# Final stage of a hybrid GLA and mixture-of-experts layer: sixteen row gathers issued ahead of the roots, VectorE sums reordered against its norms

### What is the reference?

```python
D_MODEL, SEQ, N_EXPERTS, TOP_K_IN_GROUP = 1024, 1024, 16, 2
def rms_norm(x, gain):
    y = x * lax.rsqrt(jnp.mean(x * x, axis=-1, keepdims=True) + NORM_EPS)
    return y * gain
def reference(...):
    h = x
    ...                                   # mixer and memory attention
    h = h + concatenate([mix, mem_o]) @ w_out
    # every token goes to two experts of 16, weighted by its gates
    h = h + hierarchical_moe(rms_norm(h, ffn_norm), ...)
    return rms_norm(h, final_norm)
```

### Which lines change?

GpSimd issues all sixteen gathers first, in the same order; then the roots of tiles 0 to 3 in one instruction of four columns, and then those of tiles 4 to 7 one by one. VectorE sums tiles 0 to 5, then does two norms, and from there alternates one tile's sum with two norms; the norms of tiles 6 and 7 come last. ScalarE and SyncE are as before, and no transfer or pass over a tile is added or dropped.

```diff
@@ block.gpsimd
-            def norm_of(t):
-                pool.wait_ge(f_meansq, t + 1)
-                pool.tensor_tensor(f_inv[:, t:t + 1], f_mean[:, t:t + 1], minus_half[:, 0:1], ALU.pow).then_inc(f_rstd, 1)
-
-            AHEAD = 3
-            for t in range(TILES + AHEAD):
-                if t < TILES:
-                    gather_y(t, 0)
-                if t >= AHEAD:
-                    norm_of(t - AHEAD)
-                if t < TILES:
-                    gather_y(t, 1)
+            def norms_of(t, n):
+                pool.wait_ge(f_meansq, t + n)
+                pool.tensor_tensor(f_inv[:, t:t + n], f_mean[:, t:t + n], minus_half[:, 0:n], ALU.pow).then_inc(f_rstd, n)
+
+            for t in range(TILES):
+                for choice in range(2):
+                    gather_y(t, choice)
+            norms_of(0, 4)
+            for t in range(4, TILES):
+                norms_of(t, 1)
@@ block.vector
-            for t in range(TILES + 1):
-                if t < TILES:
-                    sum_tile(t)
-                if t > 0:
-                    norm_out(t - 1)
+            LEAD = 6
+            for t in range(TILES):
+                sum_tile(t)
+                if t >= LEAD - 1:
+                    for n in range(2):
+                        norm_out(2 * (t - LEAD + 1) + n)
+            for t in range(2 * (TILES - LEAD + 1), TILES):
+                norm_out(t)
```

### Where does the old version spend its time?

One profiled execution on the slowest core, in us unless ns is written; L12 is line 12 of the kernel. 1 busy time (PEld: TensorE's weight loads), 2 busy tenths in 40 slices (PEclk: granted clock), 3 DMA queues, 4 the chain that ended last, 5 costly groups with the idle time before them and its releaser, 6 DMA issues. The chain is left out here.

```text
span 875.0 us, 12959 instructions
## 1 busy us (share of the span) xinstructions
PE 778.2 (89%) x4030; PEld 633.3 (72%) x4031; DVE 454.3 (52%) x723; ACT 373.0 (43%) x624; POOL 213.7 (24%) x317
## 2 busy tenths in 40 slices
PE   5899999999999989999999998928999999999600
PEld 4798776799999877767767765416888888788500
DVE  5801333211114364465465462683967799664267
ACT  6703366513114363433333331404866688553122
POOL 2440000100002343354344320012222123111083
PEclk9999999999999989999999999857999999999955
DMA  8421110121210340312622513275997799966287
GB/s 312 149 53 49 49 49 18 37 55 37 55 50 18 108 182 1 121 43 78 229 78 80 169 60 133 96 246 189 377 403 255 291 399 402 371 239 243 112 296 279
DMA packets 61339, 140.24 MB, mean 160 GB/s; under 512 B 3760, under 2 KB 23248, under 8 KB 61296
## 3 DMA queue, kind: packets, MB, share of 16 engines
q1 hardware_dynamic: 51168, 104.41, 33.9%
q0 software_dynamic: 6528, 22.16, 7.6%
q10 hardware_dynamic: 3600, 13.11, 3.7%
HBM read 106.11 MB, written 33.55 MB: 160 GB/s over the span
## 5 line engine op out<-in xcount | busy, mean ns | idle before, releaser
L1990 PE MATMUL bank<-weight_parts,rowsT_parts 128*128 (+1 forms) x576 | 144.3, 400 | 2.3 <-DVE rowsT_parts L1570 1.4
L1691 PE MATMUL bank<-weight_pieces,xT_parts 128*128 128x384 f32 (+1 forms) x768 | 136.3, 337 | 0.6 <-DVE xT_parts L1164 0.5
L1691 PEld LDWEIGHTS bank<-weight_pieces,xT_parts 128*128 128x128 f32 x768 | 134.6, 188 | 1.2 <-DVE xT_parts L1164 0.8
L1990 PEld LDWEIGHTS bank<-weight_parts,rowsT_parts 128*128 128x128 f32 x576 | 107.7, 191 | 25.7 <-issue 2.0
L1858 PE MATMUL bank<-weight_ring,region_a 128*128 128x512 f32 x256 | 123.1, 613 | 2.0 <-DVE region_a L1272 1.2
L1691 PE MATMUL bank<-xT_parts,weight_pieces 128*128 128x512 f32 x480 | 114.7, 397 | 1.9 <-ACT activations L871 1.9
L1691 PEld LDWEIGHTS bank<-xT_parts,weight_pieces 128*128 128x128 f32 x480 | 90.3, 190 | 25.2 <-issue 6.6
L1565 DVE TENSOR_TENSOR weight_parts<-staging,weight_parts x43 | 98.5, 2290 | 17.5 <-ACT weight_parts L1071 17.0
L1169 DVE TENSOR_TENSOR weight_pieces<-work,weight_pieces 128x1024 fp32r<-128x1024 f32 (+2 forms) x30 | 33.1, 1104 | 114.7 <-ACT weight_pieces L864 114.6
L1071 ACT ACTIVATE weight_parts<-staging x43 | 82.6, 1921 | 6.2 <-issue 4.2
L1858 PEld LDWEIGHTS bank<-weight_ring,region_a 128*128 128x128 f32 x256 | 46.5, 195 | 43.6 <-issue 42.6
(11 more groups left out here) (239 smaller groups left out, 1083.8 us busy)
## 6 DMA issues: line engine op xcount, KB each, us to landing
staging<-in_w_up SPq DMA_DIRECT2D x28, 1024.0 KB, 9.9
staging<-in_w_down SPq DMA_DIRECT2D x15, 1024.0 KB, 9.7
y_rows<-zeros SPq DMA_DIRECT2D x8, 1024.0 KB, 7.5
y_rows<-region_a ACTq DMA_DIRECT2D x12, 512.0 KB, 6.9
y_rows<-work ACTq DMA_DIRECT2D x12, 512.0 KB, 5.7
work<-in_gla_w_in SPq DMA_DIRECT2D x10, 512.0 KB, 3.6
work<-in_gla_w_in SPq DMA_DIRECT2D x12, 384.0 KB, 3.2
activations<-in_x SPq DMA_DIRECT2D x8, 512.0 KB, 8.3
```

The lines of the kernel that those rows point to most:

```text
L1691: ins = pe.matmul(o, stationary, moving, start=(k0 + k == 0 and a + c == 0), stop=(k0 + k == KD - 1 and a == 1))
L1990: ins = pe.matmul(psum[2 + 4 * u][:, :], rowsT[u][:, a, p * KD // 2 + k, :], slot_of(p, b, slice(k * 2 * FF, (k + 1) * 2 * FF), e), start= ...
```

### What were the times without the change?

| | |
|---|---|
| Time, median of 3 runs | 877.16 us (871.87 to 879.14) |
| Time of the profiled execution | 876.73 us |
| Its span in the trace | 875.0 us |
| First gather issued / last VectorE pass ends / end of span | 830.68 / 871.45 / 875.0 us |
| Gathers: DMA_INDIRECT on GpSimd, 16 | 937 / 955 / 1866 ns (min, median, max); issue to landing 4.4 / 5.5 / 8.3 us |
| Output stores: 7 of 512 KB, 2 of 256 KB | median 4.9 us and 2.1 us from issue to landing |
| DMA from 828 to 875 us | 13.11 MB, of which the gathers' queue 8.39 MB and the output's queue 4.19 MB |

### What did the forecast say?

VectorE and the DMA engines bind the last 44 us almost equally. Tile 5's sums end near 854, 15.6 us more end VectorE near 869.8, then 3.55 plus 0.5 us: gain about 1.2 us, 875.9 us, within 871.5 and 880.0.

### What happened to the run time?

Change in run time: -0.43%.

The changed kernel takes 874.01 us (median of 20 runs, 868.1 to 878.1), the one before 877.33 us (20 runs, 871.87 to 881.82). The ratio is 0.9957, with a 95% interval of 0.9941 to 0.9974: a small gain. The profiled execution took 873.89 us, its span is 872.1 us. The prediction had 875.9 us within 871.5 and 880.0.

A forecast was written before the change was run, and what follows sets the result against it.

The forecast's parts named there:

- the last root hidden: End of the last 44 us: the last root hides behind norms 4 to 6; the wait there was 0.97 us.
- the stores out of the gathers' way: Last 44 us: gathers no longer share the DMA engines with output stores, which start some 11 us later.
- VectorE and the DMA engines bind almost equally: Last 44 us: VectorE's 24 passes fill some 31 us, so no order wins more than about 5 us, 0.6%.
- gathers run at 362 GB/s: Gathers alone: a tile's 1.05 MB takes 2.9 us, so tile 5 lands near 851.5 and its sums end near 854.
- the forecast's own counter-case: Gather issues, stretched to 1.58 us plus gaps while VectorE is busy, delay the first root; end some 4 us later, near 881.
- VectorE needs 18.3 us: From tile 5's sum: sums end near 854, then 15.6 us of norms and sums, so VectorE ends near 869.8.
- 0.5 us of added backlog of stores: After VectorE's last pass: the last four tiles, handed over within 5 us, add 0.5 us to the 3.55 us to the end.

The follow-up runs named there:

- the first sum held: The changed kernel, but VectorE's first sum waits until the gathers of tile 7 have landed; measured 894.15 us (one run).

### Why was the prediction right, and which of its terms were off?

**The outcome.** The change takes 877.33 us to 874.01 us, ratio 0.9957 (0.9941 to 0.9974); twelve more runs gave 0.9965 (0.9941 to 0.9988). The forecast was 875.9 us, a gain of 1.2 us or 0.1%, with 93% for a change of under 1%. The sign and the range held, and so did the mechanism in the main: the last root hidden, the stores out of the gathers' way. The size was forecast too small against the medians. For the last stage alone the traces give 1.4 us, close to the forecast, but two errors that cancel had a part in that, as shown below, so the closeness is partly luck.

**The main cause.** VectorE spends less time waiting in the last stage, above all for the last root. From its first to its last pass it took 36.3 and 37.1 us in two traces of the kernel before, and 34.8 and 36.0 us in two of the changed one; its idle time in there fell from 6.0 and 6.9 to 4.5 and 5.6 us, while its passes take 30.3 us before and 30.4 us after. In the means of two traces each the stage is 1.4 us shorter:

- 0.97 us is the wait for the last root. In the old order VectorE stands 0.97 us in front of the last norm, in both traces; in the new one norms 4 to 6 cover it. VectorE's order does this: with that alone the wait was gone, with only the gathers moved first it was still 0.97 us.
- 0.45 us is waiting for rows, 5.0 and 5.9 us before, 4.5 and 5.6 us after. This is less than the two traces of one kernel differ.
- 0.25 us lies behind the last pass, 3.55 and 3.5 us before, 3.3 us in both traces after.
- The time to the first sum and the passes went 0.1 us each the other way.

The stores do cost waiting: with both orders of before and only the stores held until the last rows had landed, the stall of 2.75 and 2.18 us at tile 4 vanished and the waits for rows fell to 3.3 us. The changed kernel keeps its stores away from the gathers too (the first store goes out at 855.34, the last gather at 850.95), but little of that gain is left, as its six sums in a row ask for rows faster than they land and wait in front of tiles 1, 2, 4 and 5.

**Both halves of the change are needed.** With VectorE's new order alone, gathers and roots alternate on GpSimd, the last gather goes out 27.9 us behind the first instead of 21.6, VectorE waits 8.9 us for rows and the stage takes 47.3 us, against 44.3 and 45.3 before; the whole kernel took 876.34 us, no gain (1.0007, 0.9981 to 1.0033). With the gathers first alone, VectorE's norm 0 stands 10.14 us for a root that lies behind sixteen gathers; the kernel took 882.91 us (1.0071, 1.0043 to 1.0099). The prediction treated the change as one and did not say that neither half gains alone.

**The step that VectorE and the DMA engines bind almost equally, so that at most 5 us can be won.** Nothing here contradicts it. VectorE's passes fill 30 us of the stage in every kernel, and the shortest stage seen was 42.7 us.

**The step that gathers run at 362 GB/s, a tile every 2.9 us, so that tile 5 is there some 20.8 us behind the first gather.** This step was mis-sized, and its reason was not the one that counted. Tile 5's sum began 22.1 and 23.3 us behind the first gather. (The sum itself has a slip: 837.5 + 5 x 2.9 is 852.0, not 851.5, so it should have read 21.3 us and a gain of 0.7 us.) The forecast let the DMA rate set the tiles and took the issues to be free; the runs show that the stretched issues made them late. With VectorE kept idle, sixteen issues took 18.7 us instead of 21.6 and 22.4, and tile 5 was there after 20.0 us instead of 22.0 and 23.2. That is the forecast's own counter-case (issues stretched by VectorE). It came true in part, at 3 to 4 us of issue time, not the 8 feared: the first root ran right behind the last gather at 851.98, and norm 0 at 854.03 followed the sums without a wait. The rate was no constant either: in the changed kernel gathers alone ran at 329 GB/s from 842 to 847 us and at 391 GB/s from 851 to 855 us.

**The step that from the start of tile 5's sum VectorE needs 18.3 us, and then 4.05 us pass to the end.** Both were too long, by 1.0 and 0.8 us. The sums, norms and halves took 17.3 us (851.51 to 868.84). The forecast added up the durations of single passes, 1.28 and 1.30 us, but neighbouring passes overlap in the trace: from the start of a pair of sums to the norms behind it 2.52 us pass (851.51 to 854.03), and from a pair of norms to the next sums 2.39 us (854.03 to 856.42). The 0.5 us of added backlog of stores did not show: behind the last pass came 3.3 us, against 3.55 and 3.5 before. The stores of the first four tiles were through when the last four tiles came: the DMA engines moved nothing from 864 to 865 us, and were full (98% to 103%) from 866 to 871 us. These 1.8 us nearly cancel the late tiles: the forecast has 43.2 us for the stage, measured were 42.7 and 44.0.

**Where the rest of the 3.3 us is.** The traces give 44.8 - 43.35 = 1.4 us for the stage, two executions each, with a spread of 1.0 and 1.3 us inside each pair. A second reading uses all runs. In the stage TensorE is idle at a granted clock of 0.50 (1.2 GHz), while ahead of it the clock is mostly 1.00 (2.4 GHz). The product of span and mean granted clock varies far less than the span does: two executions of the changed kernel with spans of 866.4 and 876.3 us have products of 829.1 and 829.0, and all twenty lie between 827.8 and 830.6. So the product takes out most of the spread that comes with the granted clock, and a microsecond of the stage counts half in it. It is 830.35 in the mean of 64 runs of before and 829.41 in 32 of after; twice the difference is 1.9 us (1.3 to 2.5). The measure is rough: for the kernels with VectorE's order alone, the gathers first alone and the stores held it makes the stage 2.3 us longer, 7.1 us longer and 1.0 us shorter than before, where the traces have it 2.5, 7.2 and 0.1 us longer. The means of the same runs differ by 876.44 - 873.57 = 2.9 us (1.8 to 3.9). The two intervals overlap, so the microsecond between 1.9 and 2.9 may be nothing. If it is real, it lies ahead of the stage, where no code was changed, and the traces give no sign of it. Where the granted clock ran alike there (0.98 from 200 to 400 us, 0.69 from 550 to 600 us), the first gather went out at 829.39 and 829.52 us in the changed kernel, and at 828.75 us in the one before with its output stores held. Two medians 3.3 us apart should not be taken as 3.3 us won in the stage.

### What carries over to other kernels?

Two engines that feed each other belong in one plan: hoisting DMA issues on one engine delays what stands behind them on that engine, so the consumer's order has to move with them. Here neither half gained alone, and one of them lost 0.7%. When loads and stores share full DMA engines, holding the stores can take away a wait for loads, but it pays only if they do not end up behind the last pass: all stores held gave the earliest end of VectorE (39.0 us) and still no gain, as 5.9 us of stores followed. Before a bandwidth goes into a sum for a train of transfers, look whether the engine that issues them keeps up: here, with no stores in the way, the last rows came 5.9 to 6.4 us behind the last issue whether VectorE worked or not, and what moved was the issue.

### What did the runs show of the hardware?

- A gather's issue on GpSimd waits for VectorE's running pass. In the changed kernel an issue began at 834.40, within VectorE's pass from 834.01 to 835.30, took 1.71 us and ended 0.81 us behind that pass. In the eight traces here every issue that took 1.00 us or more began within a pass and ended 0.81 to 0.87 us behind its end, while with VectorE idle all sixteen took 0.93 to 0.96 us. An issue that began within 0.1 us of the start of a pass was not held up (0.94 us at 849.43, with a pass from 849.36, in the changed kernel's second trace). The Trainium skill, page "SBUF — State Buffer", section "SBUF: two separate sides", says that a VectorE operation with two SBUF inputs and a GpSimd operation that reads SBUF exclude each other on a shared port pair: the one that starts first has it for its whole instruction. The trace agrees in that the issue is held to the end of the pass, 1.71 us instead of 0.94, and each sum and norm reads two SBUF tensors; what on the issue's side takes the port no run here shows.
- Stores and gathers in flight together split the DMA engines about evenly: 55.2% and 48.1% from 854.7 to 856.7 us of the kernel before. The Trainium skill, page "DMA: Bandwidth & Descriptors", section "SWDGE vs HWDGE vs iDMA", says that GpSimd's DMAs and those of the other engines feed different queues inside each DMA engine, which it serves in turn; by that, the split agrees.
- The DMA engines can be almost fully busy at different rates with gathers alone. Whether VectorE works is not what decides it. With VectorE idle they moved 324 GB/s at a share of 0.94 (the gathers first alone, 843.2 to 847.2 us) and 410 GB/s at 1.01 (the first sum held, 844 to 848 us); with VectorE busy 329 GB/s at 0.95 and 391 GB/s at 1.00 (the changed kernel, 842 to 847 and 851 to 855 us). What sets the difference was not isolated.
